# Spreading the evacuations of the upward projection and of the first feed forward over the chunks of the next group, and loading silu's table in a place of its own

## The chip, the cores and the metric

The kernel runs on one core of one Trainium2 chip. The metric is the device time of one execution in microseconds (us). Five engines take part: TensorE (PE) multiplies, ScalarE (ACT) and VectorE (DVE) work on tiles in SBUF and read TensorE's results from PSUM, SyncE (SP) starts the transfers from HBM, and GpSimd (POOL) does next to nothing here. Each engine works through its own list of instructions in order, and they wait for each other through semaphores.

## What is computed

Two transformer blocks stand one behind the other, all in float32. The first has two layers of attention with four kinds of heads. The second has an mLSTM layer and an MLA (latent attention) layer, each followed by a feed forward with a convolution. The change touches two stages of the second block:

```
# mLSTM inputs: the "upward projection"
x_m = h @ w_up                                   # 1024 -> 2048, 512 tokens (256 context, 256 latent)
x_c = jax.nn.silu(_dwconv(x_m, conv_w, conv_b))  # three taps along the tokens
...
# feed forward
gate, up = jnp.split(h @ w_in, 2, axis=-1)       # 1024 -> 2 * 2816
return (jax.nn.silu(_dwconv(gate, conv_w, conv_b)) * up) @ w_out
```

The feed forward of the mLSTM layer (in the code the one with `l == 0`) works on 512 tokens, that of the MLA layer (`l == 1`) on 256.

## The kernel before

**Matmuls in three parts.** A float32 product is made of three matmuls in a shorter format: weights and inputs are split into a high part and a rest, and high times high, high times rest and rest times high are added up in PSUM (`linear`, its matmuls at line 758 or 763). ACT copies out the high part and DVE subtracts it from the original to get the rest. For the inputs these are `feed_to` on both engines (ACT line 1262, DVE line 1717, tile `xs`), for the weights `weights_to` (ACT line 1238, DVE line 1692, tile `ws`).

**Chunks, groups and slots.** The contraction is cut into chunks of 128 rows. A projection is cut into groups: in both stages here a group has 8 chunks (numbered 0 to 7 below) and four outputs of 128 channels by 512 tokens, each in a PSUM bank of its own, so a chunk is 4 outputs x 3 = 12 matmuls. `xs` holds two chunks: ACT can copy chunk k when chunk k - 2 has been multiplied, DVE makes its rest after that, and TensorE needs the rest before it can begin the chunk. One slot of weights holds four chunks. The slot that is wanted next is split right behind chunk 1 and chunk 5 of a group (the last two lines of `feed_to`), in two halves on each engine. There are 8 banks, so a group's banks are wanted again by the group after the next.

**What is done with a group's outputs.** While TensorE works on group g, ACT and DVE finish the outputs of group g - 1 between their chunks; a loop over `k` (the chunk) sets by hand in which place each step stands, in the same way on both engines:

- in the upward projection (`m_up`, four groups, then a turn of the loop without matmuls) for each of four outputs: ACT takes it out of its bank twice, as the middle tap of the convolution (`centre_tap`, line 1453) and as a copy (line 1470); DVE adds the two outer taps (`outer_taps`, lines 1965 and 1967); ACT applies silu (line 1474);
- in the first feed forward (`ffn`, `l == 0`, eleven groups `ffn_in`) a group holds two gates and two ups: per pair ACT takes the gate out twice (lines 1453 and 1588) and the up once (line 1591), DVE adds the outer taps, ACT applies silu (line 1596), and DVE multiplies with the up (line 2210);
- in group 1 (the second) of both stages ACT also scales the residual in two halves, behind its copies of chunks 6 and 7 (`scale_residual`: line 1449 in the upward projection, line 1445 in the feed forward).

ACT holds one set of function tables at a time. The set with silu is loaded in front of the first silu of each stage (rows ACT_TABLE_LOAD at lines 1474 and 1596); the set with exp and ln is asked for by name at line 1220.

Of the kernel before, what the change touches and what calls it, by code (L numbers as in the profile page):

```python
# [369 lines left out]
N = ticket_plan()  # L370
# [21 lines left out]
def build(nc, tokens, stream, side, params, params1, consts, onehot, out, scratch):  # L392
    with ExitStack() as ctx:
# [819 lines left out]
        def _(act_):  # L1213
# [4 lines left out]
            def exp_ln_tables():  # L1218

                act_.preload_act_table_set("natural_log_exp_and_others")  # L1220

            exp_ln_tables()
            act_.wait_ge(small_ready, 3)

# [230 lines left out]
            for i in range(5):  # L1455
                if i < 4:
                    nxt = G("m_up", i)
                for k in range(KD):
                    if i < 4:
                        feed_to(nxt.q0 + k)  # L1460
                    if i and 1 <= k < 3:
                        for p in range(2 * k - 2, 2 * k):
                            j = 4 * (i - 1) + p
                            n = N(("m_up", i - 1), p)
                            act_.wait_ge(bank_full[n % BANKS], n // BANKS + 1)
                            if j >= 4:

                                act_.wait_ge(silu_ready, j - 3)
                            centre_tap(mqk[:, j % 4, :], n, T2, par_at("mconv_w", 3 * j, 3), par_at("mconv_b", j))
                            do(xm[:, j, :], ps(n), ACT.Copy).then_inc(bank_free[n % BANKS], 1)  # L1470
                    if i and 2 <= k < 6:
                        j = 4 * (i - 1) + k - 2
                        act_.wait_ge(conv_ready, seen(conv_ready))
                        do(xc[:, j, :], mqk[:, j % 4, :], ACT.Silu).then_inc(silu_ready, 1)
                    if i == 1 and k >= 6:
                        scale_residual(0, 0, k - 6)
            exp_ln_tables()
            act_.wait_ge(bank_free[N("m_gates") % BANKS], N("m_gates") // BANKS + 1)

# [83 lines left out]
            def ffn(l, lo):  # L1563

                groups, per = ((NFF // 2, 2), (6, 4))[l]
                for i in range(groups + 1):
                    last = i == groups
                    nxt = G("ffn_out", l) if last else G("ffn_in", l, i)
                    before = G("ffn_in", l, i - 1).tickets // 2 if i else 0

                    start = int(l == 0 and not last)
                    for k in range(KD):
                        feed_to(nxt.q0 + k)
                        for p in range(before):
                            if k != start + 2 * p // before:
                                continue
                            j = per * (i - 1) + p
                            n = N(G("ffn_in", l, i - 1).name) + (p if l else 2 * p)
                            act_.wait_ge(bank_full[n % BANKS], n // BANKS + 1)
                            if j >= 4:  # L1580

                                act_.wait_ge(ffa_ready, NFF * l + j - 3)
                            centre_tap(ctmp[:, j % 4, lo:], n, T2 - lo, par_at(("fconv_w", l), 3 * j, 3),
                                       par_at(("fconv_b", l), j)).then_inc(centre_ready, 1)
                            if l:
                                do(fup[:, j % 4, :], ps(n), ACT.Copy).then_inc(bank_free[n % BANKS], 1)
                                continue
                            do(graw[:, j % 4, :], ps(n), ACT.Copy).then_inc(bank_free[n % BANKS], 1)
                            n += 1
                            act_.wait_ge(bank_full[n % BANKS], n // BANKS + 1)  # L1590
                            do(fup[:, j % 4, :], ps(n), ACT.Copy).then_inc(bank_free[n % BANKS], 1)
                        if 2 <= k < 2 + before:
                            j = per * (i - 1) + k - 2
                            c = ctmp[:, j % 4, lo:]
                            act_.wait_ge(conv_ready, seen(conv_ready))
                            do(c, c, ACT.Silu).then_inc(act_silu, 1)
                        if i == 1 and k >= 6:
                            scale_residual((1, 3)[l], lo, k - 6)
                    if last:
                        exp_ln_tables()  # L1600
                        feed(nxt)
# [74 lines left out]
        def _(dve):  # L1676
# [302 lines left out]
            for i in range(5):  # L1979
                if i < 4:  # L1980
                    nxt = G("m_up", i)
                for k in range(KD):
                    if i < 4:
                        feed_to(nxt.q0 + k)
                    if i and 1 <= k < 5:

                        j = 4 * (i - 1) + k - 1
                        n = N(("m_up", i - 1), k - 1)
                        dve.wait_ge(bank_free[n % BANKS], n // BANKS + 1)
                        outer_taps(mqk[:, j % 4, :], xm[:, j, :], par_at("mconv_w", 3 * j, 3), 2)  # L1990

# [196 lines left out]
            def ffn(l, segs):  # L2188
# [3 lines left out]
                for i in range(groups + 1):  # L2192
                    last = i == groups
                    nxt = G("ffn_out", l) if last else G("ffn_in", l, i)
                    before = G("ffn_in", l, i - 1).tickets // 2 if i else 0
                    for k in range(KD):
                        feed_to(nxt.q0 + k)
                        if 1 <= k < 1 + before:
                            j = per * (i - 1) + k - 1
                            n = N(G("ffn_in", l, i - 1).name) + (k - 1 if l else 2 * (k - 1))  # L2200
                            raw = fup[:, j % 4, 0:T] if l else graw[:, j % 4, :]
                            dve.wait_ge(centre_ready, seen(centre_ready))
                            dve.wait_ge(bank_free[n % BANKS], n // BANKS + 1)
                            outer_taps(ctmp[:, j % 4, lo:], raw, par_at(("fconv_w", l), 3 * j, 3), len(segs))
                        if 3 <= k < 3 + before:
                            j = per * (i - 1) + k - 3
                            n = N(G("ffn_in", l, i - 1).name) + (k - 3 if l else 2 * (k - 3) + 1)
                            dve.wait_ge(act_silu, seen(act_silu))
                            dve.wait_ge(bank_free[n % BANKS], n // BANKS + 1)
                            v.tensor_tensor(ffa[:, j, lo:], ctmp[:, j % 4, lo:], fup[:, j % 4, lo:], ALU.mult  # L2210
                                            ).then_inc(ffa_ready, 1)
# [260 lines left out]
```

## Time and profile before

| | |
|---|---|
| runs before, us | 2337.72, 2338.24, 2345.36 (median 2338.24) |
| the profiled execution, us | 2337.17 |
| its span, first to last instruction, us | 2335.3 |
| TensorE busy | 2251.0 us, 96% of the span |
| VectorE busy | 1352.0 us, 58% |
| ScalarE busy | 1193.7 us, 51% |

Read it like this. The profiled execution took 2337.17 us, 1.9 us more than its span. TensorE's busy time has the matmuls' whole length in it, and neighbouring matmuls overlap, so the busy share does not say how long TensorE could have worked without a gap; the starts of the rows do. Times in the rows are counted from the start of the span.

### The profile page before, as it was taken

How to read it: one execution, taken by the hardware profiler on the slowest of the kernel's cores; microseconds unless marked ns; L12 is line 12 of the kernel's file. 1: busy time of each engine (PE TensorE's matmuls, PEld its weight loads, DVE VectorE, ACT ScalarE, POOL GpSimd, SP SyncE). 2: the span in 40 equal slices, each digit the busy share in tenths (PEclk: the TensorE clock that was granted, in tenths of full speed). 3: DMA queues.
4: the chain of work that ended last, by engine and by line, in shares of the span. 5: the costliest groups of instructions: out<-in, count | busy, mean ns of one | idle time of the engine just before them, and what ended most of it. 6: DMA issues, size and time to landing. Idle time of an engine off the chain costs nothing.

```text
span 2335.3 us, 33830 instructions
## 1 busy us (share of the span) xinstructions
PE 2251.0 (96%) x13598; PEld 1859.4 (80%) x13598; DVE 1352.0 (58%) x2258; ACT 1193.7 (51%) x2020; POOL 0.2 (0%) x4
## 2 busy tenths in 40 slices
PE   8999999999999999999999999999999998899998
PEld 8759999857999777787677676867777876668998
DVE  6665655666665655445666654365656345546764
ACT  4656545555554564444344443366655336546764
POOL 0000000000000000000000000000000000000000
PEclk9999999999999999999999999999999999999999
DMA  8864555793455213222122221222222222214542
GB/s 309 326 246 145 183 185 179 289 358 125 170 185 186 91 55 108 91 91 99 63 73 72 72 73 54 91 73 90 91 90 92 107 72 91 90 37 146 184 161 106
DMA packets 45721, 312.31 MB, mean 134 GB/s; under 512 B 4951, under 2 KB 7255, under 8 KB 8580
## 3 DMA queue, kind: packets, MB, share of 16 engines
q1 hardware_dynamic: 45572, 310.20, 36.7%
q8 instruction: 108, 1.77, 0.3%
q14 instruction: 41, 0.34, 0.0%
HBM read 309.11 MB, written 1.07 MB: 133 GB/s over the span
## 4 chain that ended last, share of the span: by engine, by line
PE 83%; DVE 8%; ACT 7%; issue 2%; DMA 0%; ACTq 0%; DVEq 0%; SPq 0%
PE bank L758 59%; PE bank L763 8%; DVE ws L1692 3%; ACT ws L1238 2%; PE bank L967 2%; PE bank L1129 1%; DVE xs L1717 1%; PE bank L1028 1%; PE bank L1100 1%; PE bank L953 1%; PE bank L831 1%; PE bank L952 1%; PE bank L1009 1%; PE bank L1191 1%; ACT xs L1262 1%
## 5 line engine op out<-in xcount | busy, mean ns | idle before, releaser
L758 PE MATMUL bank<-xs,ws 128*128 128x256 f32 (+1 forms) x9648 | 1567.1, 324 | 40.7 <-DVE xs L1717 30.7
L758 PEld LDWEIGHTS bank<-xs,ws 128*128 128x128 f32 x9648 | 1400.0, 191 | 209.8 <-DVE xs L1717 46.4
L1692 DVE TENSOR_TENSOR ws<-ring,ws 128x1024 fp32r<-128x1024 f32 x464 | 547.8, 1222 | 279.3 <-ACT ws L1238 279.1
L1238 ACT ACTIVATE ws<-ring 128x1024 fp32r<-128x1024 f32 x464 | 464.7, 1050 | 281.6 <-PE bank L758 273.8
L1717 DVE TENSOR_TENSOR xs<-arena,xs 128x512 fp32r<-128x512 f32 (+1 forms) x286 | 162.4, 581 | 302.4 <-ACT xs L1262 301.2
L1262 ACT ACTIVATE xs<-arena 128x512 fp32r<-128x512 f32 (+1 forms) x286 | 149.2, 539 | 338.7 <-PE bank L758 226.8
L1717 DVE TENSOR_TENSOR xs<-hT,xs 128x512 fp32r<-128x512 f32 (+1 forms) x216 | 133.0, 619 | 178.5 <-ACT xs L1262 178.4
L763 PE MATMUL bank<-ws,xs 128*128 128x512 f32 (+1 forms) x1008 | 228.5, 386 | 6.3 <-ACT arena L1499 2.2
L1262 ACT ACTIVATE xs<-hT 128x512 fp32r<-128x512 f32 (+1 forms) x216 | 122.9, 575 | 199.0 <-PE bank L758 190.3
L763 PEld LDWEIGHTS bank<-ws,xs 128*128 128x128 f32 x1008 | 187.3, 188 | 46.3 <-DVE xs L1717 3.2
L1714 DVE SCALAR_TENSOR_TENSOR xs<-xT,par,xs 128x256 fp32r<-128x256 f32 x112 | 51.2, 480 | 11.9 <-ACT xs L1260 11.9
L1260 ACT ACTIVATE xs<-xT,par 128x256 fp32r<-128x256 f32 x112 | 51.8, 495 | 6.8 <-DVE xT L1732 6.8
L831 PE MATMUL bank<-con 128*128 128x256 f32 x210 | 49.4, 388 | 2.2 <-DVE arena L2229 2.2
L967 PE MATMUL bank<-arena,cs 128*32 128x256 f32 x768 | 51.4, 385 | 0.0
L831 PEld LDWEIGHTS bank<-con 128*128 128x128 f32 x210 | 40.3, 194 | 11.2 <-issue 6.0
L1453 ACT ACTIVATE arena<-bank,par 128x512 f32<-128x512 f32 (+1 forms) x60 | 41.8, 697 | 11.1 <-PE bank L758 11.1
L1272 ACT ACTIVATE arena<-xT 128x512 f32<-128x512 f32 (+1 forms) x52 | 28.5, 562 | 36.4 <-DVE xT L2155 26.6
L1876 DVE SCALAR_TENSOR_TENSOR arena<-bank,arena 128x384 f32<-128x384 f32 x40 | 22.3, 558 | 41.2 <-PE bank L953 41.2
L1377 ACT ACTIVATE arena<-arena 128x128 f32<-128x128 f32 x40 | 16.1, 402 | 58.4 <-DVE arena L1879 58.4
L1129 PE MATMUL bank<-arena 128*128 128x512 f32 (+1 forms) x128 | 42.7, 488 | 0.1
L1965 DVE SCALAR_TENSOR_TENSOR arena<-arena,par 128x510 f32<-128x510 f32 (+1 forms) x60 | 38.9, 648 | 3.3 <-ACT arena L1470 3.3
L1967 DVE SCALAR_TENSOR_TENSOR arena<-arena,par 128x510 f32<-128x510 f32 (+1 forms) x60 | 39.2, 653 | 2.1
(263 smaller groups left out, 1472.4 us busy)
## 6 DMA issues: line engine op xcount, KB each, us to landing
ring<-in_stream SPq DMA_DIRECT2D x233, 1024.0 KB, 4.8
arena<-in_side SPq DMA_DIRECT2D x56, 1024.0 KB, 6.7
arena<-bias_vectors SPq DMA_DIRECT2D x1, 1536.0 KB, 9.1
hT<-in_tokens SPq DMA_DIRECT2D x1, 1024.0 KB, 5.4
arena<-in_tokens SPq DMA_DIRECT2D x1, 1024.0 KB, 12.9
out<-arena SPq DMA_DIRECT2D x2, 512.0 KB, 3.1
arena<-in_params SPq DMA_DIRECT2D x1, 918.0 KB, 8.5
arena<-bias_vectors SPq DMA_DIRECT2D x1, 706.0 KB, 10.6
```

The source lines that it names most:

```text
L758: ins = mm(ps(n, c, c + g.T), a[wi][:, p * P:(p + 1) * P], x[xi], start=first, stop=last)
L763: ins = mm(ps(n, 0, width), x[xi][:, (p // nh) * P:(p // nh + 1) * P], a[wi][:, (p % nh) * 512:(p % nh) * 512 + width], start=first, stop= ...
L831: mm(ps(n, at, at + cols), ones, con[:, 0:cols], start=True, stop=True)
L967: ins = mm(bank[n % BANKS][c:c + 32, 0:T], cs[:, k, 2 * ADA_B - 2 - 2 * u:2 * ADA_B + 30 - 2 * u], wd[:, k, :], start=(u == 0 and k < 4), ...
L1129: ins = mm(ps(n, T_AT[st_], T2), mv[:, st_, h * T2 + e * P:h * T2 + (e + 1) * P], mP[:, 0, OFF[st_]:OFF[st_] + T2 - T_AT[st_]], start=(st_ ...
L1238: do(ws[:, i % 2, 0, c], ring[:, w % R, c], ACT.Copy).then_inc(w_high, 1)
L1260: do(split_x(q, 0), source(g, k), ACT.Identity, scale=par_at(g.gain, k)).then_inc(x_high, 1)
L1262: do(split_x(q, 0), source(g, k), ACT.Copy).then_inc(x_high, 1)
L1453: return do(dst, ps(n, 0, cols), ACT.Identity, scale=w[:, 1:2], bias=b)
L1692: ins = v.tensor_tensor(ws[:, i % 2, 1, c], ring[:, w % R, c], ws[:, i % 2, 0, c].bitcast(F32), ALU.subtract)
L1714: stt(split_x(q, 1), source(g, k), par_at(g.gain, k), split_x(q, 0).bitcast(F32), ALU.mult, ALU.subtract).then_inc(x_done, 1)
L1717: v.tensor_tensor(split_x(q, 1), source(g, k), split_x(q, 0).bitcast(F32), ALU.subtract).then_inc(x_done, 1)
```

## The change

On ACT, each output of the upward projection gets a chunk of its own: output p is taken out behind chunk 1 + p, where before outputs 0 and 1 stood behind chunk 1 and outputs 2 and 3 behind chunk 2. Silu moves from behind chunks 2 to 5 to behind chunks 3 to 6, and DVE's outer taps from behind chunks 1 to 4 to behind chunks 2 to 5. In the first feed forward the pairs are taken out behind chunks 2 and 3 (before 1 and 2), silu stands behind chunks 4 and 5 (before 2 and 3), DVE's taps behind chunks 3 and 4 (before 1 and 2) and its multiply behind chunks 5 and 6 (before 3 and 4). The last turn of both loops is as before, and so are the second feed forward's places. In all three stages the table set with silu is loaded by name once ACT has handed out group 0.

```diff
+            def silu_tables():
+                act_.preload_act_table_set("silu_and_others")
...
-                    if i and 1 <= k < 3:
-                        for p in range(2 * k - 2, 2 * k):
+                    if i:
+                        for p in range(4):
+                            if k != (1 + p if i < 4 else 1 + p // 2):
+                                continue
                             j = 4 * (i - 1) + p
...
-                    if i and 2 <= k < 6:
-                        j = 4 * (i - 1) + k - 2
+                    if i and 0 <= k - (3 if i < 4 else 2) < 4:
+                        j = 4 * (i - 1) + k - (3 if i < 4 else 2)
                         act_.wait_ge(conv_ready, seen(conv_ready))
...
+                if i == 0:
+                    silu_tables()
...
-                    start = int(l == 0 and not last)
+                    start = 2 * int(l == 0 and not last)
...
-                        if 2 <= k < 2 + before:
-                            j = per * (i - 1) + k - 2
+                        if start + 2 <= k < start + 2 + before:
+                            j = per * (i - 1) + k - start - 2
...
+                    if i == 0:
+                        silu_tables()
...
-                    if i and 1 <= k < 5:
+                    p = k - (2 if i < 4 else 1)
+                    if i and 0 <= p < 4:
...
-                        if 1 <= k < 1 + before:
-                            j = per * (i - 1) + k - 1
+                        p = k - start - 1
+                        if 0 <= p < before:
+                            j = per * (i - 1) + p
...
-                        if 3 <= k < 3 + before:
-                            j = per * (i - 1) + k - 3
+                        p = k - start - 3
+                        if 0 <= p < before:
+                            j = per * (i - 1) + p
```

What this moves in the engines' lists is shown at three places. The changed kernel's line numbers are 4 to 14 higher.

On DVE in the upward projection, from chunk 5 of group 1 to chunk 3 of group 2 (`xs` is the rest of a chunk, `ws` that of a slot of weights, `arena` the taps). Before:

```order
L1717 TENSOR_TENSOR xs<-hT,xs 128x512
L1692 TENSOR_TENSOR ws<-ring,ws 128x1024 x2
L1717 TENSOR_TENSOR xs<-hT,xs 128x512 x4
L1692 TENSOR_TENSOR ws<-ring,ws 128x1024 x2
L1965 SCALAR_TENSOR_TENSOR arena<-arena,par 128x2x255
L1967 SCALAR_TENSOR_TENSOR arena<-arena,par 128x2x255
L1717 TENSOR_TENSOR xs<-hT,xs 128x512
```

The same place in the changed kernel:

```order
L1727 TENSOR_TENSOR xs<-hT,xs 128x512
L1702 TENSOR_TENSOR ws<-ring,ws 128x1024 x2
L1975 SCALAR_TENSOR_TENSOR arena<-arena,par 128x2x255
L1977 SCALAR_TENSOR_TENSOR arena<-arena,par 128x2x255
L1727 TENSOR_TENSOR xs<-hT,xs 128x512 x4
L1702 TENSOR_TENSOR ws<-ring,ws 128x1024 x2
L1727 TENSOR_TENSOR xs<-hT,xs 128x512
L1975 SCALAR_TENSOR_TENSOR arena<-arena,par 128x2x255
L1977 SCALAR_TENSOR_TENSOR arena<-arena,par 128x2x255
L1727 TENSOR_TENSOR xs<-hT,xs 128x512
```

Behind the weights at chunk 1 the taps no longer stand in front of chunk 2's rest; behind the weights at chunk 5 a pair of taps now stands in front of chunk 6's rest, where nothing stood.

On DVE in the first feed forward, from chunk 5 of a group to chunk 2 (before) or 4 (changed) of the next (line 2210, in the changed kernel 2224, is the multiply with the up). Before:

```order
L1717 TENSOR_TENSOR xs<-hT,xs 128x512
L1692 TENSOR_TENSOR ws<-ring,ws 128x1024 x2
L1717 TENSOR_TENSOR xs<-hT,xs 128x512 x4
L1692 TENSOR_TENSOR ws<-ring,ws 128x1024 x2
L1965 SCALAR_TENSOR_TENSOR arena<-arena,par 128x2x255
L1967 SCALAR_TENSOR_TENSOR arena<-arena,par 128x2x255
L1717 TENSOR_TENSOR xs<-hT,xs 128x512
```

Changed:

```order
L1727 TENSOR_TENSOR xs<-hT,xs 128x512
L1702 TENSOR_TENSOR ws<-ring,ws 128x1024 x2
L2224 TENSOR_TENSOR arena<-arena 128x512
L1727 TENSOR_TENSOR xs<-hT,xs 128x512
L2224 TENSOR_TENSOR arena<-arena 128x512
L1727 TENSOR_TENSOR xs<-hT,xs 128x512 x3
L1702 TENSOR_TENSOR ws<-ring,ws 128x1024 x2
L1727 TENSOR_TENSOR xs<-hT,xs 128x512 x2
L1975 SCALAR_TENSOR_TENSOR arena<-arena,par 128x2x255
L1977 SCALAR_TENSOR_TENSOR arena<-arena,par 128x2x255
L1727 TENSOR_TENSOR xs<-hT,xs 128x512
```

Again the taps leave the place between the weights and chunk 2's rest, and one multiply comes to stand between the weights and chunk 6's rest.

On ACT in the upward projection, behind chunk 2 of group 1 before (two outputs are taken out, then the table, then the first silu):

```order
L1262 ACTIVATE xs<-hT 128x512
L1453 ACTIVATE arena<-bank,par 128x512
L1470 ACTIVATE arena<-bank 128x512
L1453 ACTIVATE arena<-bank,par 128x512
L1470 ACTIVATE arena<-bank 128x512
L1474 ACT_TABLE_LOAD
L1474 ACTIVATE arena<-arena 128x512
L1262 ACTIVATE xs<-hT 128x512
```

In the changed kernel, from chunks 6 and 7 of group 0 to chunk 3 of group 1:

```order
L1266 ACTIVATE xs<-hT 128x512 x2
L1224 ACT_TABLE_LOAD
L1266 ACTIVATE xs<-hT 128x512 x2
L1242 ACTIVATE ws<-ring 128x1024 x2
L1457 ACTIVATE arena<-bank,par 128x512
L1476 ACTIVATE arena<-bank 128x512
L1266 ACTIVATE xs<-hT 128x512
L1457 ACTIVATE arena<-bank,par 128x512
L1476 ACTIVATE arena<-bank 128x512
L1266 ACTIVATE xs<-hT 128x512
```

The table load stands behind group 0's last copy, and one output instead of two stands between two copies. The number of table loads in the whole list is 15 before and after.

## Rows read from the trace of the kernel before

**Rows 1.** The page: busy us of the engines, share of the span, instructions.

```profile
PE 2251.0 (96%) x13598; PEld 1859.4 (80%) x13598; DVE 1352.0 (58%) x2258; ACT 1193.7 (51%) x2020; POOL 0.2 (0%) x4
```

**Rows 2.** Who waited for whom: us in total, times, longest us.

```profile
PE bank L758 <- DVE xs L1717: 30.7, 34, 3.5
```

**Rows 3.** Timeline of PE, upward projection: start us, us, what [idle before <-releaser].

```profile
787.89 11.21 PE L758 MATMUL bank<-xs,ws 128*128 128x512 f32 x48 [0.48 <-DVE xs L1717]
...
804.61 19.33 PE L758 MATMUL bank<-xs,ws 128*128 128x512 f32 x84 [1.74 <-DVE xs L1717]
824.67 3.03 PE L758 MATMUL bank<-xs,ws 128*128 128x512 f32 x12 [0.73 <-DVE xs L1717]
...
851.44 13.91 PE L758 MATMUL bank<-xs,ws 128*128 128x512 f32 x60 [0.30 <-DVE xs L1717]
```

**Rows 4.** Timeline of PE, first feed forward.

```profile
1548.51 22.25 PE L758 MATMUL bank<-xs,ws 128*128 128x512 f32 x96 [0.46 <-DVE xs L1717]
...
1617.67 22.05 PE L758 MATMUL bank<-xs,ws 128*128 128x512 f32 x96 [0.68 <-DVE xs L1717]
1640.40 22.05 PE L758 MATMUL bank<-xs,ws 128*128 128x512 f32 x96 [0.68 <-DVE xs L1717]
...
1776.81 53.40 PE L758 MATMUL bank<-xs,ws 128*128 128x512 f32 x234 [0.68 <-DVE xs L1717]
```

**Rows 5.** Timeline of ACT and DVE, first feed forward, group 3.

```profile
1613.20 2.36 DVE L1692 TENSOR_TENSOR ws<-ring,ws 128x1024 fp32r<-128x1024 f32 x2 [0.26 <-ACT ws L1238]
1614.03 0.76 ACT L1453 ACTIVATE arena<-bank,par 128x512 f32<-128x512 f32 x1
...
1615.48 0.75 DVE L1965 SCALAR_TENSOR_TENSOR arena<-arena,par 128x510 f32<-128x510 f32 x1
1615.64 0.64 ACT L1262 ACTIVATE xs<-hT 128x512 fp32r<-128x512 f32 x1
...
1616.93 0.69 DVE L1717 TENSOR_TENSOR xs<-hT,xs 128x512 fp32r<-128x512 f32 x1
...
1623.98 2.00 ACT L1238 ACTIVATE ws<-ring 128x1024 fp32r<-128x1024 f32 x2
...
1625.06 2.36 DVE L1692 TENSOR_TENSOR ws<-ring,ws 128x1024 fp32r<-128x1024 f32 x2 [0.26 <-ACT ws L1238]
...
1627.34 0.69 DVE L1717 TENSOR_TENSOR xs<-hT,xs 128x512 fp32r<-128x512 f32 x1
```

**Rows 6.** Timeline of DVE, first feed forward, group 1: a multiply, then chunk 4's rest.

```profile
1574.79 0.68 DVE L2210 TENSOR_TENSOR arena<-arena 128x512 f32<-128x512 f32 x1
...
1575.40 0.69 DVE L1717 TENSOR_TENSOR xs<-hT,xs 128x512 fp32r<-128x512 f32 x1
```

**Rows 7.** Timeline of ACT and DVE, upward projection, group 2.

```profile
820.98 0.76 ACT L1453 ACTIVATE arena<-bank,par 128x512 f32<-128x512 f32 x1
...
822.11 0.77 ACT L1453 ACTIVATE arena<-bank,par 128x512 f32<-128x512 f32 x1
822.43 0.74 DVE L1965 SCALAR_TENSOR_TENSOR arena<-arena,par 128x510 f32<-128x510 f32 x1
...
823.92 0.69 DVE L1717 TENSOR_TENSOR xs<-hT,xs 128x512 fp32r<-128x512 f32 x1
```

**Rows 8.** Timeline of ACT: chunk 0 of group 1, table load, residual halves.

```profile
790.98 0.63 ACT L1262 ACTIVATE xs<-hT 128x512 fp32r<-128x512 f32 x1 [2.16 <-PE bank L758]
...
801.38 1.28 ACT L1474 ACT_TABLE_LOAD   x1
...
811.13 1.90 ACT L1449 ACTIVATE xT<-xT 128x2048 f32<-128x2048 f32 x1
...
1581.24 2.92 ACT L1445 ACTIVATE xT<-xT,fold 128x512 f32<-128x512 f32 x4
```

**Rows 9.** Timeline of PE and ACT, second feed forward.

```profile
2120.20 118.41 PE L758 MATMUL bank<-xs,ws 128*128 128x256 f32 x984 [0.57 <-issue]
...
2139.71 0.40 ACT L1262 ACTIVATE xs<-hT 128x256 fp32r<-128x256 f32 x1
```

More of the change, by code:

```diff
@@ L1984, in _ @@
                         feed_to(nxt.q0 + k)
-                    if i and 1 <= k < 5:
-                        j = 4 * (i - 1) + k - 1
-                        n = N(("m_up", i - 1), k - 1)
+                    p = k - (2 if i < 4 else 1)
+                    if i and 0 <= p < 4:
+                        j = 4 * (i - 1) + p
+                        n = N(("m_up", i - 1), p)
                         dve.wait_ge(bank_free[n % BANKS], n // BANKS + 1)
@@ L2195, in ffn @@
                     before = G("ffn_in", l, i - 1).tickets // 2 if i else 0
+                    start = 2 * int(l == 0 and not last)
                     for k in range(KD):
                         feed_to(nxt.q0 + k)
-                        if 1 <= k < 1 + before:
-                            j = per * (i - 1) + k - 1
-                            n = N(G("ffn_in", l, i - 1).name) + (k - 1 if l else 2 * (k - 1))
+                        p = k - start - 1
+                        if 0 <= p < before:
+                            j = per * (i - 1) + p
+                            n = N(G("ffn_in", l, i - 1).name) + (p if l else 2 * p)
                             raw = fup[:, j % 4, 0:T] if l else graw[:, j % 4, :]
@@ L2204, in ffn @@
                             outer_taps(ctmp[:, j % 4, lo:], raw, par_at(("fconv_w", l), 3 * j, 3), len(segs))
-                        if 3 <= k < 3 + before:
-                            j = per * (i - 1) + k - 3
-                            n = N(G("ffn_in", l, i - 1).name) + (k - 3 if l else 2 * (k - 3) + 1)
+                        p = k - start - 3
+                        if 0 <= p < before:
+                            j = per * (i - 1) + p
+                            n = N(G("ffn_in", l, i - 1).name) + (p if l else 2 * p + 1)
                             dve.wait_ge(act_silu, seen(act_silu))
```

## The prediction

> **What bounds the kernel now.** The page's busy times come first: TensorE is busy 96% of the span, VectorE 58%, ScalarE 51% [rows 1]. So the time is TensorE's matmuls plus the gaps between them, and an edit on the other two engines counts only where it closes or opens such a gap. The list of waits says which gaps to look at: TensorE's matmuls waited 30.7 us, in 34 places, for the rest of a chunk from DVE [rows 2]. TensorE's own timeline then shows where. Both stages of the change have these gaps, at the same place in every group.
>
> Their size is read from starts, since neighbouring matmuls overlap. Without a gap, 138 more matmuls took 53.40 - 22.05 = 31.35 us [rows 4], 0.227 us each, so a chunk of 12 takes 2.72 us and a group of 8 chunks 21.76. In the first feed forward a group's rows start 22.73 us apart [rows 4], so each loses 0.97 us, of which the row shows 0.68 as idle. From chunk 2 of group 0 (1548.51) to chunk 2 of group 10 (1776.81) there are 80 chunks; 228.30 us less 217.60 leaves 10.70, of which 0.19 are lost ahead of group 1: **10.51 us** that the change can touch. In the upward projection there are 21 chunks from chunk 6 of group 0 (787.89) to chunk 3 of group 3 (851.44) [rows 3]: 63.55 less 57.12, **6.43 us**. Together 16.94.
>
> What ends last before a gap is read from DVE's timeline. Behind chunk 1, DVE does the weights (1613.20 to 1615.48), then a pair of taps, and begins chunk 2's rest only at 1616.93, while ACT had its copy ready at 1616.28 [rows 5]. TensorE starts at 1617.67, 0.05 after that rest. The taps took 1.45 us between the weights and the rest. In the upward projection it is the same (1.49 us from 822.43 to 823.92 [rows 7]), and there chunk 3 is late too (the last gap of 0.30 [rows 3]), since ACT takes out two outputs and applies silu before it copies that chunk; in group 1 the table load adds to that gap, 1.74 instead of 0.3 [rows 3, 8].
>
> **The change, part by part.** I count from S, the start of a group's chunk 0, and place each step by the rows. The slot's weights on ACT begin 0.87 us after the next chunk starts (1623.98 against chunk 4 at 1617.67 + 2 x 2.72 = 1623.11 [rows 4, 5]); DVE's half begins 1.08 later (1625.06) and gives way to the next rest 2.28 after that (1627.34) [rows 5]. A rest is followed by its chunk 0.74 after it begins (1616.93 to 1617.67).
>
> *Chunk 2, first feed forward.* With the taps gone, the rest begins at S + 0.87 + 1.08 + 2.28 = S + 4.23 and the chunk can start at S + 4.97. It is wanted at S + 5.44. The gap of 0.97 closes, with 0.47 to spare. By the same count the old order gives S + 4.23 + 1.45 + 0.74 = S + 6.42, 0.98 late, as the trace has it.
>
> *Chunk 2, upward projection.* Here ACT takes out one output ahead of the copy: it is done with the weights at S + 2.77 (1614.03, where S is 1617.67 - 0.97 - 5.44 [rows 4, 5]), output 0 in 1.13 (820.98 to 822.11 [rows 7]), the copy with its handover 0.67, then 0.74: S + 5.31 to 5.37, against 5.44. It closes with only 0.1 to spare.
>
> *Chunks 3, 4 and 5.* Each now has at most one output, one silu and one pair of taps beside it. In the upward projection that is 0.6 (copy) + 1.13 + 0.6 on ACT and 0.7 + 1.5 on DVE, both under 2.72. Nothing is late, and chunk 3's gap (0.62 us in groups 2 and 3, 2.05 in group 1) goes.
>
> *Chunk 6, upward projection.* This is where it is paid back. A pair of taps now stands between the weights of chunk 5 and chunk 6's rest. From chunk 4's start: 0.87 + 1.08 + 2.28 + 1.49 + 0.74 = 6.46, wanted at 5.44: **1.02 us late in each of groups 1, 2 and 3**, 3.06. In group 1, ACT's last silu waits for those taps, and the first residual half (1.90 [rows 8]) and chunk 7's copy stand behind it: taps end at about 5.75, silu 0.55, half 1.95, copy to start 1.4, so chunk 7 at 9.7 instead of 6.46 + 2.72 = 9.18: another 0.5. Sum left: **3.57**.
>
> *Chunk 6, first feed forward.* One multiply stands there, 0.61 from its start to the next rest [rows 6]. No row of before shows it in this place, but it is the same instruction on the same engine behind the same kind. 4.23 + 0.61 + 0.74 = 5.58 against 5.44: 0.14 late, ten times 1.4. Bounds: nothing (hidden by the 0.47 that chunk 6 has to spare now) and 0.30 (0.69 for the multiply and 2.36 for the weights, no overlap). I take 0.14. The second multiply stands behind chunk 6's rest and is covered. In group 1 the residual halves (2.92 each [rows 8]) make chunk 0 of group 2 late: from chunk 4's start weights 2.77 + silu 0.52 + copy 0.54 + half 2.83 + copy 0.52 + half 2.83 + 1.42 = 11.43 against 0.14 + 10.88 = 11.02: 0.41. Sum left: **1.81**.
>
> *The table loads.* The number stays. In the upward projection the load goes into ACT's idle time before group 1's first copy, 2.16 us [rows 8], for a load of 1.28: nothing, and up to 0.9 more would be hidden. The feed forward has such a place too. In the second feed forward nothing is gained, since TensorE's row runs on from chunk 0 through all of groups 0 and 1 [rows 9]; the load moves in front of group 1's first copy, which stood at 2139.71 [rows 9]. With 1.28 more, and about 0.9 for copy and rest, that chunk is ready near 2142; it is wanted at 2120.20 plus 192 matmuls of 0.120, 2143.3. Hidden, with some 1.4 us to spare.
>
> *The last turns* stand as before, so what follows each stage starts earlier by what the stage saved.
>
> **Sum.** 16.94 - 3.57 - 1.81 = **11.6 us gained**. With the bounds (0 to 0.30 at the feed forward's chunk 6; taps and weights 0.15 longer or 0.1 shorter at the upward projection's; halves 0.2 either way) the gain is 9.3 to 13.3. The profiled execution's 2337.17 becomes 2325.6; the median stands 1.07 above it, so I forecast **2326.7**, with 2324.9 to 2329 as this case's own range.
>
> **Rivals.**
> *The gap moves and stays large.* If both multiplies, or other work of 1.2 us, came ahead of chunk 6's rest in the feed forward, each group would lose 0.75 instead of 0.14: 6.1 more, a gain of 5.5, 2332.8. For it: DVE is the engine that is late now. Against it: the changed order has one multiply there. 0.10.
> *Chunk 6 is hardly late.* If DVE gets through its weights and taps sooner than counted, only the residual halves of 0.9 us are left: a gain of 16.0, 2322.2. Against it: the same intervals reproduce today's 0.97. 0.11.
> *The change does not do what it says.* If TensorE's regular gap came from having only two chunks in `xs`, the order of the other work would not matter, and the time stays 2338. Chunk 0 had left its buffer when ACT wrote chunk 2 at 1615.64, and the copy was ready 0.65 before DVE began [rows 5]: the buffer is not what is late. 0.04. (The Trainium skill, "Perfetto Trace Analysis", section "Optimization Strategy", says that the same gap repeating can mean too little room for the next tile; by that rule the gap would stay, and this trace speaks against it.)
> *Slower: a bank comes free too late.* Outputs are taken out later: the last one in the upward projection now ends near S + 10.2 (7.2 before). The bank is wanted by the group after, at S + 21.8. Each us beyond that would cost TensorE one us per group, in about 12 groups; it turns into a loss of 7 us if the banks came 1.5 us late, that is 13 us later than I count. 0.03. (The Trainium skill, "PSUM — Partial Sum Buffer", section "Summary: rules for kernel authors", asks to evacuate promptly; by that rule alone this change is wrong, but the trace shows over 11 us of room.)
>
> **How the numbers follow.** My case 0.72, the fuller gain 0.11, half the gain 0.10, no change 0.04, slower 0.03. A measurement here tells 0.3% from no change, 7 us. My case and the fuller gain lie beyond it, and of half the gain a fifth: faster 0.85, same 0.12, slower 0.03. The range of 2322 to 2333 takes in my case whole and about half of each neighbour; some 0.17 is left out.
>
> **What would show it right or wrong.** In the timeline of the changed kernel TensorE's rows should break ahead of chunk 6, not chunk 2: about 0.7 us of idle time in groups 1 to 3 of the upward projection, and almost none in the feed forward, where the groups should start about 21.9 us apart (22.73 before). The upward projection's 1.74 should be gone and the table load lie in ACT's idle time. I am wrong if groups of the feed forward start more than 22.3 apart, if a gap at chunk 2 stays in the upward projection (its margin is 0.1), or if the weight copies on ACT wait for something new.

## The result and the profile after

The changed kernel ran in 2322.1 us (median of four: 2320.63 to 2326.27), the kernel before in 2337.98 (the three runs ahead of the prediction and one more: 2337.27 to 2345.36): a ratio of 0.9928, 95% interval 0.9904 to 0.9952. It is faster by more than 0.3%, and by more than forecast: 2322.1 lies at the lower edge of the range of 2322 to 2333, below the 2324.9 to 2329 of the forecast's own case, and the ratio applied to the median ahead of the prediction (2338.24 x 0.9928) gives 2321.4, below the range. The profiled execution took 2321.76 us with a span of 2319.9: 15.4 us less than before, where 11.6 were forecast.

The page of the changed kernel, first line of busy times (us, share of the span, instructions; against [rows 1]):

```profile
PE 2244.9 (97%) x13598; PEld 1856.6 (80%) x13598; DVE 1352.8 (58%) x2258; ACT 1194.1 (51%) x2020; POOL 0.2 (0%) x4
```

The same work is done in less time. Its list of waits (us in total, times, longest; against [rows 2]):

```profile
PE bank L758 <- DVE xs L1727: 20.3, 19, 3.5
```

There were 34 such waits before; now there are 19. TensorE's timeline in the upward projection, up to the matmuls of the next step (line 1062), against [rows 3]:

```profile
788.15 22.06 PE L758 MATMUL bank<-xs,ws 128*128 128x512 f32 x96 [0.48 <-DVE xs L1727]
810.89 22.44 PE L758 MATMUL bank<-xs,ws 128*128 128x512 f32 x96 [0.68 <-DVE xs L1727]
834.01 27.52 PE L758 MATMUL bank<-xs,ws 128*128 128x512 f32 x120 [0.68 <-DVE xs L1727]
...
861.36 10.89 PE L1062 MATMUL bank<-arena,ring 128*128 128x512 f32 x25
```

The rows break ahead of chunk 6, no longer at chunks 2 and 3: once in group 1 and once in group 2, but not in group 3: the last 120 matmuls (10 chunks, from chunk 6 of group 2) run on to the end of the stage. The first feed forward, from its layer norm (line 817) to the next one, against [rows 4]:

```profile
1529.54 1.98 PE L817 MATMUL bank<-arena,con 128*128 128x512 f32 x4 [0.72 <-ACT arena L1549]
...
1541.72 3.04 PE L758 MATMUL bank<-xs,ws 128*128 128x512 f32 x12 [0.75 <-DVE xs L1727]
1545.19 285.09 PE L758 MATMUL bank<-xs,ws 128*128 128x512 f32 x1248 [0.44 <-DVE xs L1727]
...
1906.86 1.98 PE L817 MATMUL bank<-arena,con 128*128 128x512 f32 x4 [0.72 <-ACT arena L1549]
```

From chunk 2 of group 0 on, TensorE's row does not break at all for at least 1248 matmuls. A row without a break can still lose a little time in each group; how much is worked out from DVE's rows further down.

For the balance I cut the span at rows that both kernels have. In the kernel before these are, beside 787.89 of [rows 3] (TensorE's timeline again):

```profile
865.19 7.03 PE L1062 MATMUL bank<-arena,ring 128*128 128x512 f32 x16
...
1532.86 1.98 PE L817 MATMUL bank<-arena,con 128*128 128x512 f32 x4 [0.72 <-ACT arena L1541]
...
1919.03 1.98 PE L817 MATMUL bank<-arena,con 128*128 128x512 f32 x4 [0.72 <-ACT arena L1541]
```

| stretch | before, us | after, us | saved | forecast |
|---|---|---|---|---|
| start to chunk 6 of group 0 of the projection | 787.89 | 788.15 | -0.26 | 0 |
| upward projection, to the first matmul of line 1062 | 77.30 | 73.21 | 4.09 | 6.43 - 3.57 = 2.86 |
| to the layer norm of the first feed forward | 667.67 | 668.18 | -0.51 | 0 |
| first feed forward, to the next layer norm | 386.17 | 377.32 | 8.85 | 10.51 - 1.81 = 8.70 |
| rest of the span | 416.27 | 413.04 | 3.23 | 0 |
| sum | 2335.3 | 2319.9 | 15.4 | 11.6 |

The two stages of the change gave 12.94, 1.4 more than forecast, nearly all of it in the projection. The other 2.46 stand in stretches where the forecast had no gain. The two questions for the experiments are therefore: what of the forecast's waits did not come, and is the last 3.23 the change's doing.

### The profile page after: what moved, and what is told of

The parts are those of the page before. It is cut to its first block, busy times and chain, and to the rows that moved or that the text cites. A ratio compares the mean times of both kernels' runs of the same rounds, so it can differ in the third digit from the quotient of the medians.

```text
span 2319.9 us, 33830 instructions
## 1 busy us (share of the span) xinstructions
PE 2244.9 (97%) x13598; PEld 1856.6 (80%) x13598; DVE 1352.8 (58%) x2258; ACT 1194.1 (51%) x2020; POOL 0.2 (0%) x4
## 3 DMA queue, kind: packets, MB, share of 16 engines
HBM read 309.11 MB, written 1.07 MB: 134 GB/s over the span
## 4 chain that ended last, share of the span: by engine, by line
PE 87%; DVE 6%; ACT 5%; issue 1%; DMA 0%; ACTq 0%; DVEq 0%; SPq 0%
PE bank L758 62%; PE bank L763 8%; PE bank L967 2%; DVE ws L1702 2%; ACT ws L1242 2%; PE bank L1129 1%; PE bank L1028 1%; PE bank L1100 1%; PE bank L953 1%; PE bank L952 1%; DVE xs L1727 1%; PE bank L1009 1%; PE bank L831 1%; PE bank L1191 1%; PE bank L1062 1%
## 5 line engine op out<-in xcount | busy, mean ns | idle before, releaser
L758 PE MATMUL bank<-xs,ws 128*128 128x256 f32 (+1 forms) x9648 | 1560.1, 323 | 31.7 <-DVE xs L1727 20.3
```

Of the source, the lines that this page charges most:

```text
L758: ins = mm(ps(n, c, c + g.T), a[wi][:, p * P:(p + 1) * P], x[xi], start=first, stop=last)
```

## The experiments

Stage times below are cut as in the table: the projection from chunk 6 of its group 0 to line 1062, the feed forward from layer norm to layer norm. They repeat between executions to 0.1 us, so they tell small edits apart that the whole time does not. Edits are shown against the changed kernel, except that the table loads alone are shown against the kernel before.

**The kernel before again.** No edit.

> The kernel before, unchanged, to see how far its executions scatter and which share of the full TensorE clock each was granted. The profiled execution of before was granted 0.996, that of the change 0.997, and 3.0 of the 15.5 us between them arose where the kernel before ran at the lower of the two clock levels late in the program. Theory A (chance): the granted clock scatters over the same values as in the changed kernel, 0.995 to 0.998, and the times scatter by 2 to 4 us with it. Theory B (the change keeps the clock up): the granted clock stays at 0.996 or below here in nearly every execution, and above that in the changed kernel.

Measured: 2337.27 us (12 runs, 2335.21 to 2339.89), ratio 0.9994 [0.9986, 1.0003]; projection 77.27, feed forward 386.19. The granted clock was 0.995 to 0.997, and 0.997 in seven of the twelve, with times 4.7 us apart: theory A, not B.

**The change again.** No edit.

> The changed kernel again. Theory A: granted clock 0.995 to 0.998, times 2319 to 2326, ratio 0.994 to 0.995 over many executions (12.5 us of shorter stages). Theory B: clock 0.997 or above in nearly all, ratio 0.992 to 0.993.

Measured: 2325.37 us (6 runs, 2321.52 to 2332.12), ratio 0.9941 [0.9924, 0.9958]; projection 73.18, feed forward 377.35. The stages repeat to 0.04; the whole time of one unchanged kernel scatters over 10.6 us. It goes with the mean granted clock of the execution: 2321.52 and 2322.05 us at 0.997, 2324.14 at 0.996, 2326.6 and 2326.87 at 0.995, 2332.12 at 0.992. The kernel before, over this run's and the control's 31 executions, does the same: 2333.52 and 2334.53 at 0.998, 2336.4 in the mean at 0.997, 2337.8 at 0.996, 2338.95 at 0.995, 2345.61 at 0.992. At equal clock the difference of the two kernels is 14.6, 13.7, 12.2 and 13.5 us (0.997, 0.996, 0.995, 0.992), near the 12.9 that the two stages save. Clock and time scatter more than either theory had it (0.992 to 0.997 here), but no more in one kernel than in the other: the mean granted clock is 0.996 over these 31 executions of the kernel before, and 0.996 over the ten of the changed kernel (these six and the four of the result).

Where the clock goes can be seen in one stretch. TensorE's timeline in the second feed forward, 48 matmuls behind the same wait: first the kernel before, in its profiled execution,

```profile
2240.59 7.46 PE L758 MATMUL bank<-xs,ws 128*128 128x256 f32 x48 [1.99 <-DVE xs L1717]
```

then the same code in this section's first run,

```profile
2241.06 6.12 PE L758 MATMUL bank<-xs,ws 128*128 128x256 f32 x48 [1.98 <-DVE xs L1717]
```

and the changed kernel:

```profile
2226.56 6.13 PE L758 MATMUL bank<-xs,ws 128*128 128x256 f32 x48 [1.98 <-DVE xs L1727]
```

The windows around these matmuls (us, busy us and count of PE, PEld, DVE, ACT and POOL, granted clock as a share of full speed, DMA share, GB/s), kernel before and then changed:

```profile
2240.00:2248.00 8.00, 7.41 (x48) 7.25 (x48) 6.49 (x15) 4.92 (x12) 0.00 (x0) 0.79 0.38 133
```

```profile
2226.00:2233.00 7.00, 6.13 (x48) 5.89 (x48) 6.89 (x15) 5.38 (x12) 0.00 (x0) 1.00 0.41 152
```

At full speed (2.4 GHz) the 48 matmuls take 6.12; where the granted clock is 0.79 they take 7.46. In windows of 2 us that clock is 0.62 and 0.53 over the first 4 us, so most of that part ran at the lower level of 1.2 GHz, and 1.00 over the last 4. The code is the same in the first two rows, and the wait ahead of all three is too. So a stretch like this costs or saves over 1 us without any edit. It also happens to the changed kernel: behind the projection, in two neighbouring windows of its profiled execution,

```profile
884.00:886.00 2.00, 2.00 (x7) 1.53 (x6) 1.96 (x4) 0.00 (x0) 0.00 (x0) 0.61 0.85 352
886.00:888.00 2.00, 2.00 (x6) 1.58 (x5) 1.98 (x2) 0.48 (x1) 0.00 (x0) 0.53 0.35 139
```

after a wait of 1.84 us for split weights; the kernel before has the same wait there and full clock (1.00 from 888 to 892), and so has this repetition of the changed one (1.00 from 880 to 890). Over the whole rest of the span, from the second layer norm on, the clock was 0.98 before and 0.99 in the changed kernel, the first run here (411.45 us for that rest, against 416.27) and this one (413.72):

```profile
1919.03:2335.00 415.97, 379.24 (x2544) 329.25 (x2544) 243.56 (x442) 239.34 (x434) 0.00 (x0) 0.98 0.32 114
```

```profile
1906.86:2320.00 413.14, 375.38 (x2544) 325.43 (x2544) 243.59 (x442) 239.48 (x434) 0.00 (x0) 0.99 0.33 115
```

The kernel before reaches 411.45 there without the change, less than the changed kernel's 413.04. Nor does the table load in the second feed forward, which lies in this rest, gain anything: from its layer norm to the last one (line 817) the changed kernel took 204.34 us in both of its profiled executions here, and the kernel before 204.45 in this section's first run. The 3.23 of the balance is not the change's.

**The projection alone.** The feed forward's places and its table load as before:

```diff
-                    start = 2 * int(l == 0 and not last)
+                    start = int(l == 0 and not last)
...
-                        if start + 2 <= k < start + 2 + before:
-                            j = per * (i - 1) + k - start - 2
+                        if 2 <= k < 2 + before:
+                            j = per * (i - 1) + k - 2
...
-                    if i == 0:
-                        silu_tables()
...
-                    start = 2 * int(l == 0 and not last)
+                    start = 0
```

> Only the upward projection has the new order and its named table load; the feed forwards are as before. Both theories: TensorE's rows break at chunk 6 of groups 1 and 2 (0.68 idle) and nowhere in group 3; the stage ends 4.1 us sooner after its chunk 6 of group 0 than before; the first feed forward's groups start 22.73 apart. Theory A: 4 us shorter (ratio 0.998). Theory B: some 2 us more where the clock stays up.

Measured: 2333.43 us, ratio 0.9978 [0.9965, 0.9991]; projection 73.23, feed forward 386.25.

**The feed forward alone.** The projection's places and its table load as before:

```diff
-                            if k != (1 + p if i < 4 else 1 + p // 2):
+                            if k != 1 + p // 2:
...
-                    if i and 0 <= k - (3 if i < 4 else 2) < 4:
-                        j = 4 * (i - 1) + k - (3 if i < 4 else 2)
+                    if i and 0 <= k - 2 < 4:
+                        j = 4 * (i - 1) + k - 2
...
-                if i == 0:
-                    silu_tables()
...
-                    p = k - (2 if i < 4 else 1)
+                    p = k - 1
```

> Only the first feed forward has the new order, and both feed forwards the named table load; the upward projection is as before. Both theories: groups start 21.9 apart (22.73 before), 8.8 us over the stage; the upward projection keeps its 0.73, 1.74 and 0.3. Theory A: 8.8 us shorter (ratio 0.996). Theory B: some 2 us more.

Measured: 2327.15 us, ratio 0.9951 [0.9939, 0.9964]; projection 77.30, feed forward 377.34. Each half of the change gives its own stage's saving (4.07 and 8.83) and leaves the other stage as it was before to 0.1 us. They add up to the change.

**The last step one chunk later.** The projection's last taps go behind chunk 6's rest and its last silu behind chunk 7; the feed forward's first multiply goes behind chunk 6's rest, its second behind chunk 7's, and its residual halves behind chunk 6 of groups 1 and 2:

```diff
-                    if i and 0 <= k - (3 if i < 4 else 2) < 4:
-                        j = 4 * (i - 1) + k - (3 if i < 4 else 2)
+                    if i and k in ((3, 4, 5, 7) if i < 4 else (2, 3, 4, 5)):
+                        j = 4 * (i - 1) + (min(k - 3, 3) if i < 4 else k - 2)
...
-                        if i == 1 and k >= 6:
-                            scale_residual((1, 3)[l], lo, k - 6)
+                        if (k == 6 and 1 <= i <= 2) if l == 0 else (i == 1 and k >= 6):
+                            scale_residual((1, 3)[l], lo, k - 6 if l else i - 1)
...
-                    p = k - (2 if i < 4 else 1)
-                    if i and 0 <= p < 4:
+                    places = (2, 3, 4, 6) if i < 4 else (1, 2, 3, 4)
+                    if i and k in places:
+                        p = places.index(k)
...
-                        p = k - start - 3
+                        p = k - start - 3 - (start > 0)
```

> The changed kernel with the work that stands between chunk 5's weights and chunk 6's rest put behind chunk 6's rest: the last pair of taps of a group of the upward projection behind chunk 6 (its silu behind chunk 7), the feed forward's multiplies behind chunks 6 and 7 (changed kernel: 5 and 6), and its residual halves behind chunk 6 of groups 1 and 2 instead of chunks 6 and 7 of group 1. Theory (what DVE does between the weights and chunk 6's rest is all that is late now): no gap is left in either stage; against the changed kernel the projection ends 2.3 us sooner (2 x 1.02 and what the halves cost), the feed forward 1.7 us (10 x 0.13 and 0.4), 4 us in all, ratio to the kernel before 0.9925. Rival (the weights themselves or the copies on ACT make chunk 6 late): the gaps of 0.68 at chunk 6 of groups 1 and 2 stay, and the groups of the feed forward stay 21.89 apart.

Measured: projection 70.89 (2.32 less than the change's), feed forward 375.66 (1.66 less). TensorE's timeline has no break left in the projection from chunk 6 of group 0 (26 chunks of 12 are the 312 matmuls):

```profile
788.08 71.06 PE L758 MATMUL bank<-xs,ws 128*128 128x512 f32 x312 [0.48 <-DVE xs L1727]
...
858.97 13.46 PE L1062 MATMUL bank<-arena,ring 128*128 128x512 f32 x31
```

In the feed forward the rests of chunk 6 stand 21.76 us apart now (1595.60 and 1617.36, groups 2 and 3), which is a group without any loss. So what the changed kernel still lost was the work between the weights and the next rest, and in group 1 what ACT does behind it; that was 2.3 in the projection and 1.7 in the feed forward. The time was 2321.76 us (6 runs, 2316.98 to 2323.58), ratio 0.9932 [0.9918, 0.9946]. Its stages are 4 us shorter than the change's but the two intervals overlap: the whole time does not tell these 4 us from the clock's scatter, the stages do.

**Without the named table loads.**

```diff
-                if i == 0:
-                    silu_tables()
...
-                    if i == 0:
-                        silu_tables()
```

> The changed kernel without the three named table loads; silu's table is then loaded in front of the first silu of each stage, as before. Theory: in the new order that place has room. Worked out as in the forecast, group 1 of the projection is 0.3 us later at chunk 6, the feed forwards not at all: 0.3 us in all against the changed kernel. Rival (the named load is a good part of the gain): 1.3 us or more later in the projection and 0.8 in the feed forward.

Measured: 2321.73 us, ratio 0.9936 [0.9919, 0.9953]; projection 73.64 (0.43 more than with them), feed forward 377.36 (the same). The whole difference is in group 1 of the projection, whose gap ahead of chunk 6 (TensorE's timeline, 0.68 with the named load) is

```profile
811.11 22.49 PE L758 MATMUL bank<-xs,ws 128*128 128x512 f32 x96 [0.99 <-DVE xs L1723]
```

**The named table loads alone.** The kernel before with nothing else changed:

```diff
+            def silu_tables():
+
+                act_.preload_act_table_set("silu_and_others")
...
+                if i == 0:
+                    silu_tables()
...
+                    if i == 0:
+                        silu_tables()
```

> The kernel before with the three named table loads alone. Theory: the first silu of each stage no longer waits for its load, so the gap ahead of chunk 3 of group 1 falls from 1.74 to 0.3 idle in the projection (1.4 us) and that of the feed forward (0.43) goes, 0.8 us: 2.2 us in all against the kernel before; every other gap stays. Rival (loads are hidden already): no change.

Measured: projection 75.88 (1.42 less than before), feed forward 385.44 (0.73 less); 2335.8 us, ratio 0.9992 [0.9983, 1.0001], which is no change that the whole time can tell. TensorE's timeline, chunks 2 and 3 of group 1, against 1.74 in [rows 3]:

```profile
802.86 3.06 PE L758 MATMUL bank<-xs,ws 128*128 128x512 f32 x12 [0.73 <-DVE xs L1725]
806.21 19.33 PE L758 MATMUL bank<-xs,ws 128*128 128x512 f32 x84 [0.30 <-DVE xs L1725]
```

In the projection the load stood among late work in the old order and cost 1.4; in the new order it costs 0.4, and in a place of its own nothing.

**Two waits put back.** Both multiplies behind chunk 5's weights in every group of the feed forward, as the first rival had it; and two idle subtractions of 128x1024 on DVE behind chunk 5 of the projection's group 3, as long as a slot of weights, with results that nothing uses:

```diff
+                    if i == 3 and k == 5:
+                        for half in range(2):
+                            v.tensor_tensor(mv[:, half, 0:1024], hT[:, 0:2, :].rearrange("p a b -> p (a b)"),
+                                            hT[:, 2:4, :].rearrange("p a b -> p (a b)"), ALU.subtract)
...
-                        p = k - start - 3
-                        if 0 <= p < before:
+                        for p in range(before):
+                            if k != (start + 3 if start else 3 + p):
+                                continue
```

> The changed kernel with two costs added, each read from its own stage. In the feed forward both multiplies stand between chunk 5's weights and chunk 6's rest: by the count of the forecast each group is 0.75 late instead of 0.14, so groups start 22.5 apart (21.89 in the changed kernel). In group 3 of the projection, where the changed kernel has no gap at chunk 6 because no weights are split behind chunk 5, DVE makes two idle subtractions of a weight half's size there, ahead of the taps: chunk 6 of group 3 should be 0.7 us late. Rival (group 3 is in time for another reason, or the multiply is hidden): groups stay at 21.89, and group 3 has no gap.

Measured (one execution, 2330.9 us): feed forward 383.05, 5.73 more than the change's. TensorE's timeline, the last break of the projection and two groups of the feed forward:

```profile
858.92 5.74 PE L758 MATMUL bank<-xs,ws 128*128 128x512 f32 x24 [0.33 <-DVE xs L1727]
...
1603.77 22.07 PE L758 MATMUL bank<-xs,ws 128*128 128x512 f32 x96 [0.44 <-DVE xs L1727]
1626.27 22.05 PE L758 MATMUL bank<-xs,ws 128*128 128x512 f32 x96 [0.43 <-DVE xs L1727]
```

The feed forward's groups stand 22.50 apart, 0.74 more than 21.76, where the rival had 0.75. And group 3 of the projection has its break ahead of chunk 6 now: 858.92 against 836.54 (chunk 6 of group 2 in this run) + 21.76 = 858.30, late by 0.62, where 0.7 was expected. Once work as long as the weights stands there, the taps are late; without it they are not.

## Why the forecast was right in kind and too small

**The gap at chunk 2: right in both stages.** Neither stage has a break at chunk 2 or 3 in any group, the thin margin of 0.1 in the projection held, and the 16.94 were there to be had: 12.94 came with the change, and 3.98 (2.32 + 1.66) more with the last steps one chunk later, together 16.92.

**What comes late instead, feed forward: right.** A multiply between the weights and chunk 6's rest was to cost 0.14 a group. DVE's timeline of the changed kernel, chunk 5 to chunk 6 of one group, and chunk 6 of the next:

```profile
1617.78 0.69 DVE L1727 TENSOR_TENSOR xs<-hT,xs 128x512 fp32r<-128x512 f32 x1 [0.58 <-ACT xs L1266]
1618.73 2.36 DVE L1702 TENSOR_TENSOR ws<-ring,ws 128x1024 fp32r<-128x1024 f32 x2 [0.26 <-ACT ws L1242]
1621.01 0.68 DVE L2224 TENSOR_TENSOR arena<-arena 128x512 f32<-128x512 f32 x1
1621.61 0.68 DVE L1727 TENSOR_TENSOR xs<-hT,xs 128x512 fp32r<-128x512 f32 x1
...
1643.51 0.69 DVE L1727 TENSOR_TENSOR xs<-hT,xs 128x512 fp32r<-128x512 f32 x1
```

The rests of chunk 6 are 21.90 apart, 0.14 over 21.76. The residual halves of group 1 were to cost 0.41 at chunk 0 of group 2: from group 1 to group 2 the rests of chunk 6 are 22.29 apart (1577.43 and 1599.72), 0.39 more than the 21.90. In all 1.66 was left of the forecast's 1.81, and the stage saved 8.85 where 8.70 was forecast.

**What comes late instead, projection: the step that failed.** It was "1.02 us late in each of groups 1, 2 and 3". In group 2 the order is as I counted it: rest, weights, taps, rest, and chunk 6 is 0.97 late (834.01 - 810.89 - 21.76 = 1.36, of which 0.39 are group 1's chunk 7). DVE's timeline there:

```profile
828.59 0.69 DVE L1727 TENSOR_TENSOR xs<-hT,xs 128x512 fp32r<-128x512 f32 x1 [0.58 <-ACT xs L1266]
829.54 2.36 DVE L1702 TENSOR_TENSOR ws<-ring,ws 128x1024 fp32r<-128x1024 f32 x2 [0.26 <-ACT ws L1242]
831.82 0.74 DVE L1975 SCALAR_TENSOR_TENSOR arena<-arena,par 128x510 f32<-128x510 f32 x1
832.60 0.75 DVE L1977 SCALAR_TENSOR_TENSOR arena<-arena,par 128x510 f32<-128x510 f32 x1
833.27 0.69 DVE L1727 TENSOR_TENSOR xs<-hT,xs 128x512 fp32r<-128x512 f32 x1
```

Group 3 is the last, and no weights are split behind its chunk 5, other than the account of the kernel before says of every group: the matmuls that follow (line 1062) read `ring` themselves, not `ws`. DVE's timeline:

```profile
851.35 0.69 DVE L1727 TENSOR_TENSOR xs<-hT,xs 128x512 fp32r<-128x512 f32 x1 [0.58 <-ACT xs L1266]
851.96 0.74 DVE L1975 SCALAR_TENSOR_TENSOR arena<-arena,par 128x510 f32<-128x510 f32 x1
852.74 0.75 DVE L1977 SCALAR_TENSOR_TENSOR arena<-arena,par 128x510 f32<-128x510 f32 x1
854.07 0.69 DVE L1727 TENSOR_TENSOR xs<-hT,xs 128x512 fp32r<-128x512 f32 x1 [0.58 <-ACT xs L1266]
```

The taps are done 0.58 us before ACT has the copy ready, DVE waits for it, and chunk 6 is on time. So 2.3 was left where 3.57 was forecast: 2 x 1.0 and 0.39 for chunk 7 of group 1 (0.5 forecast). The mechanism was right and the term was counted in one group too many, because the row of one group was taken for all of them and the last group's list was not read. The run with two waits put back shows it from the other side: with work as long as the weights in that place, group 3 is 0.62 late too.

**The tables: right.** ACT's timeline in the changed kernel around chunk 0 and 1 of the projection's group 1:

```profile
789.11 1.28 ACT L1224 ACT_TABLE_LOAD   x1
...
791.21 0.63 ACT L1266 ACTIVATE xs<-hT 128x512 fp32r<-128x512 f32 x1 [0.82 <-PE bank L758]
```

The load is over 0.82 before the copy may start, and costs nothing. Without a name it costs 0.43 in the projection and nothing in the feed forward.

**The size of the whole time: a term that was missing.** The step above does not by itself carry the time out of the range: with the sizes measured, the sum is 16.94 - 2.32 - 1.66 = 12.96 and the forecast 2325.3. My range had terms for waits and none for the scatter of executions, which goes with the clock. The kernel before alone takes 2332.27 to 2345.61 us over the runs here, with mean granted clocks of 0.999 to 0.992. Of the 4.6 us between the forecast and 2322.1, 1.4 are the two stages' terms, 2.5 the other stretches of this pair of executions, and 0.7 that the profiled execution stood 1.07 below its median before and 0.34 after. That these came on the same side was, as far as the runs show, chance: the interval of the result's ratio takes in the 0.9945 that 12.94 us make, and in the repetition the change's median is 2325.37, inside my own case. A rival theory, that the change itself keeps the clock up, falls: the mean granted clock of the two kernels is the same 0.996, the unchanged kernel reaches a shorter time in the stretch behind the second layer norm, and at equal clock the kernels are 12 to 15 us apart.

**The rivals.** "Chunk 6 is hardly late" named the nearest time (2322.2) for a reason that did not hold: chunk 6 is late by 0.97 in groups 1 and 2. The gap that stays large is real where both multiplies stand ahead of the rest (0.74 a group), but the change does not put them there. The gap did not stay, so the two chunks in `xs` were not its cause. The Trainium skill, "Perfetto Trace Analysis", section "Optimization Strategy", takes a gap that repeats as a possible sign of too little room for the next tile. Here the repeating 0.97 us closed with the same two chunks in `xs`. And no bank came free too late: the version with the last step one chunk later takes outputs out no earlier than the change, and its groups take the 21.76 us of a group without loss. The Trainium skill's "PSUM — Partial Sum Buffer", section "Summary: rules for kernel authors", asks for prompt evacuation. With eight banks and four in use by a group, the later order gained 12.9 us here, of which 0.4 are the named table load's.

## What to carry to other kernels

Where one engine feeds the bound engine and does other work between two feeds, price each interval between feeds by itself: what stands there in the list, against the time that the bound engine takes for one chunk. Read that list for every group, the first and the last above all, since the regular group's row does not hold where a stage ends. And where a forecast of half a per cent is wanted, compare stages between fixed rows, or executions at equal clock, and give the range a term for the clock's scatter.

## What was not expected of the hardware

The granted clock falls in short stretches that differ from execution to execution of the same kernel, behind waits of the same length (48 matmuls in 6.12 or 7.46 us behind a wait of 1.98 or 1.99). Whole executions of the kernel before lie up to 13 us apart, as much as this change gives, and their times go with the mean granted clock; that the clock makes all of the difference was not shown. What decides whether a given stretch falls was not tried and stays open.

Idle time in the trace understates a gap: 30.7 - 20.3 = 10.4 us of waiting went, and 12.9 us of time in the two stages, since neighbouring matmuls overlap: a chunk of 12 that stands alone between two gaps lasts 3.03 in its row, where chunks without a gap start 2.72 apart, and a gap that shows as 0.68 moves the starts by 0.97.
